# A new order for the opening of a diffusion-transformer step: modulation, first norm and second tile

### Which function is being tuned?

```python
def rmsnorm(x, g):
    xf = x.astype(jnp.float32)
    y = xf * lax.rsqrt(jnp.mean(xf * xf, axis=-1, keepdims=True) + EPS)
    return (y * g.astype(jnp.float32)).astype(x.dtype)

def ada_mod(cvec, w, b):
    m = jax.nn.silu(cvec) @ w + b
    return m.reshape(*cvec.shape[:-1], N_MOD, D_MODEL)      # N_MOD 9, D_MODEL 1024

def modulate(x, g, shift, scale):
    return rmsnorm(x, g) * (1 + scale[..., None, :]) + shift[..., None, :]

def swiglu(h, w_gu, w_down):
    g, u = jnp.split(h @ w_gu, 2, axis=-1)
    return (jax.nn.silu(g) * u) @ w_down

def ffn_sublayer(x, mod, i, g, w_gu, w_down):
    shift, scale, gate = mod[..., 3 * i, :], mod[..., 3 * i + 1, :], mod[..., 3 * i + 2, :]
    return x + 0.5 * gate[..., None, :] * swiglu(modulate(x, g, shift, scale), w_gu, w_down)
```

### What was edited?

The eight scale blocks now come one after the other, without squares between them. P0's squares follow them in the list; they are summed by TensorE, which multiplies each squared chunk by the matrix of ones and accumulates in one bank, so that VectorE has no part in them and `stat` of P0 sends nothing. The load of P1 stands after the second shift block rather than after all of them, and the weight conversions wait for that same block rather than the fourth. P1's squares, statistics and modulation stand behind the FFN's blocks 0, 1 and 2 of P0 rather than 1 to 4. The small lambda computation moves from ahead of P0's modulation to behind block 4.

```diff
--- before.py
+++ after.py
@@ -123,22 +123,24 @@
     add(("ldx", "P0"))
     for c in range(8):
         put([ada([1])[c]])
-        add(("sq", "P0", 0, c))
+    put(sqs("P0", 0, 0, 8))
     put(stat("P0", 0))
     for c in range(8):
         put([ada([0])[c]])
-    add(("lam",))
-    add(("ldx", "P1"))
+        if c == 1:
+            add(("ldx", "P1"))
     put(mods("P0", 0, 0, 8))
     for j in range(5):
         put([("G", "P0", j), ("U", "P0", j)])
-        if j in (1, 2):
-            put(sqs("P1", 0, 4 * j - 4, 4 * j))
-        if j == 3:
+        if j == 0:
+            put(sqs("P1", 0, 0, 8))
+        if j == 1:
             put(stat("P1", 0))
             put(mods("P1", 0, 0, 4))
+        if j == 2:
+            put(mods("P1", 0, 4, 8))
         if j == 4:
-            put(mods("P1", 0, 4, 8))
+            add(("lam",))
     for j in range(5):
         put([("G", "P1", j), ("U", "P1", j)])
     side = spread(NJ, ada([2]), 6)
@@ -402,6 +404,10 @@
     return it[0] in ("K", "Q", "Vg", "Vd") and (it[0][0] != "V" or not is_sample(it[1]))
 
 
+def on_pe(it):
+    return it[1:3] == ("P0", 0)
+
+
 def signals(it, rt=None):
     k = it[0]
     if k == "init":
@@ -412,10 +418,12 @@
         return {"dot": 2}
     if k == "adaf":
         return {"af": 2 if it[1] % 3 == 0 else 4}
+    if k == "sq" and on_pe(it):
+        return {"sq": 1, "sp": 1}
     if k == "sq":
         return {"sq": 1, "ns": 1} if it[3] else {"sq": 1}
     if k == "stat":
-        return {"st": 1}
+        return {} if on_pe(it) else {"st": 1}
     if k == "rs":
         return {"ln": 1, "rs": 1}
     if k == "mod":
@@ -615,6 +623,9 @@
                     b = held.pop(key)
                     ring.append(b)
                     owner[b] = (RELEASED_BY[k], self.at[RELEASED_BY[k], key])
+            elif k == "sq" and on_pe(it):
+                self.bank[it] = ring[0]
+                self.bank_free[it] = [owner[ring[0]]] if ring[0] in owner else []
             elif k in RELEASED_BY:
                 b = ring.popleft()
                 if k in ("stat", "F3"):
@@ -929,7 +940,11 @@
                 else:
                     pe.wait_ge("ot", ot_done(TILES[t].src))
                 proj(PSB[plan.bank[it]], wview(ld.slot), f % 2, TILES[t].ot, "o", it[3], it[4])
-            elif k == "stat":
+            elif k == "sq" and on_pe(it):
+                pe.wait_ge("ini", 3)
+                pe.wait_ge("sq", at["sq", it])
+                e.matmul(PSB[plan.bank[it]], ONESF[:, :], SQ[:, it[3] % 2, :], start=(it[3] == 0), stop=(it[3] == 7)).then_inc(S["sp"], 1)
+            elif k == "stat" and not on_pe(it):
                 pe.wait_ge("ini", 3)
                 pe.wait_ge("ns", b4["ns"])
                 e.matmul(PSB[plan.bank[it]], ONESF[:, :], NS[:, :], start=True, stop=True).then_inc(S["st"], 1)
@@ -1070,12 +1085,16 @@
                     act.wait_ge("xr", at["xr", ("O", t, c)])
                 else:
                     act.wait_ge("xr", at["xr", ("D", t, c)])
-                if b4.get("sq", 0) >= 2:
-                    act.wait_ge("ns", b4["ns"] if c % 8 in (0, 1) else b4["ns"] - (1 if c > 2 else 0))
+                act.wait_ge("sp", c - 1 if on_pe(it) else 8)
+                if b4.get("sq", 0) >= 2 and not on_pe(it):
+                    act.wait_ge("ns", b4.get("ns", 0) if c % 8 in (0, 1) else b4["ns"] - (1 if c > 2 else 0))
                 e.activation(SQ[:, c % 2, :], XT[TILES[t].x][:, c, :], AF.Square).then_inc(S["sq"], 1)
             elif k == "rs":
                 act.wait_ge("ini", 3)
-                act.wait_ge("st", at["st", ("stat",) + it[1:]])
+                if on_pe(it):
+                    act.wait_ge("sp", 8)
+                else:
+                    act.wait_ge("st", at["st", ("stat",) + it[1:]])
                 act.wait_ge("mt", b4.get("mt", 0))
                 act.wait_ge("fm", b4.get("fm", 0))
                 e.activation(RSTD[:, :], PSB[plan.bank[("stat",) + it[1:]]], AF.Ln, scale=1.0 / D, bias=EPSC[:, 0:1]).then_inc(S["ln"], 1)
@@ -1242,7 +1261,7 @@
                                                in1=GAINS[:, 8 * n:8 * n + 8], op0=ALU.add, op1=ALU.mult).then_inc(S["af"], 1)
                     if m % 3 == 2:
                         e.tensor_scalar(GT[:, g, 8 * n:8 * n + 8], MOD[:, g, 8 * m:8 * m + 8], 1.0 if n == 1 else 0.25, None, ALU.mult).then_inc(S["af"], 1)
-            elif k == "sq":
+            elif k == "sq" and not on_pe(it):
                 c = it[3]
                 if c == 1:
                     dve.wait_ge("st", b4.get("st", 0))
@@ -1529,7 +1548,7 @@
         def cast_w(loads):
             for ld in loads:
                 if ld.first:
-                    pool.wait_ge("dot", at["dot", ("ada", 0, 3)])
+                    pool.wait_ge("dot", at["dot", ("ada", 0, 1)])
                     if ld.free:
                         pool.wait_ge(*ld.free)
                     pool.wait_ge("wb%d" % ld.slot, ld.val - 16)
```

### What does the profiler show before the change?

One profiled execution on the slowest core, in us unless ns is written; L12 is line 12 of the kernel. 1 busy time (PEld: TensorE's weight loads), 2 busy tenths in 40 slices (PEclk: granted clock), 3 DMA queues, 4 the chain that ended last, 5 costly groups with the idle time before them and its releaser, 6 DMA issues.

```text
span 3658.4 us, 49542 instructions; the slowest of 8 cores (3612.5 to 3658.4 us)
## 1 busy us (share of the span) xinstructions
PE 3305.7 (90%) x15748; PEld 1388.4 (38%) x15748; DVE 2327.5 (64%) x2742; ACT 2059.5 (56%) x2584; POOL 80.1 (2%) x137
## 2 busy tenths in 40 slices
PE   1898799899999999998999899898999889998998
PEld 0343344444444444443333333333333333333343
DVE  6456378765366566555467677766676777666643
ACT  2213353454445354343377888787787878787631
POOL 0000100000000000000000000000000000000000
PEclk9999899999999999998889999999999999999999
DMA  8788968647654878765533334233433334232443
GB/s 216 157 213 227 231 214 278 185 142 217 193 169 138 227 195 230 188 211 164 157 118 104 108 103 159 93 116 97 145 99 112 102 110 148 90 108 90 142 150 115
DMA packets 144396, 572.68 MB, mean 157 GB/s; under 512 B 16624, under 2 KB 24304, under 8 KB 139760
## 3 DMA queue, kind: packets, MB, share of 16 engines
q1 hardware_dynamic: 128800, 491.57, 41.6%
q0 software_dynamic: 15344, 77.93, 11.1%
HBM read 542.50 MB, written 90.51 MB: 173 GB/s over the span
## 4 chain that ended last, share of the span: by engine, by line
PE 63%; DVE 11%; issue 9%; ACT 8%; DMA 8%; SPq 1%; DVEq 0%; ACTq 0%; POOL 0%; POOLq 0%
PE PSA L897 29%; PE PSA L920 12%; PE PSA L1040 10%; PE PSA L1021 6%; ACT RG L1155 4%; DVE RG L1391 2%; DMA s_in<-WR 2%; DMA RG<-rope 2%; DMA RG<-w_ada 1%; DVE FIN L1376 1%; PE PSA L962 1%; DVE PSA L1228 1%; PE PSA L1048 1%; DVE TH L1271 1%; PE PSA L935 1%
## 5 line engine op out<-in xcount | busy, mean ns | idle before, releaser
L897 PE MATMUL PSA<-HB,WR 128*128 128x512 bf16 x6800 | 1605.9, 388 | 114.3 <-ACT HB L1090 45.8
L1155 ACT ACTIVATE RG<-PSA 128x1024 bf16<-128x1024 f32 x1152 | 1112.2, 1024 | 301.6 <-PE PSA L1021 259.4
L897 PEld LDWEIGHTS PSA<-HB,WR 128*128 128x128 bf16 x6800 | 670.3, 99 | 978.9 <-issue 279.1
L1391 DVE TENSOR_TENSOR RG<-RG 128x2048 f32<-128x2048 f32 x272 | 622.3, 2288 | 11.7 <-DVE RG L1391 0.5
L1040 PE MATMUL PSA<-RG 128*128 128x512 bf16 x2304 | 605.2, 386 | 13.9 <-DVE FIN L1316 11.8
L920 PE MATMUL PSA<-HID,DR 128*128 128x512 bf16 x2640 | 606.3, 381 | 6.9 <-DVE FIN L1323 3.2
L1271 DVE SCALAR_TENSOR_TENSOR TH<-TH,PSA 128x512 f32<-128x512 f32 x352 | 240.7, 684 | 397.8 <-ACT TH L1096 397.5
L1021 PE MATMUL PSA<-QTS,RG 64*128 64x512 bf16 x2304 | 388.2, 385 | 85.8 <-ACT RG L1155 81.6
L1096 ACT ACTIVATE TH<-PSA 128x512 f32<-128x512 f32 x352 | 208.7, 597 | 314.9 <-PE PSA L897 306.0
L920 PEld LDWEIGHTS PSA<-HID,DR 128*128 128x128 bf16 x2640 | 258.8, 98 | 328.6 <-issue 27.7
L1278 DVE TENSOR_TENSOR HID<-TH,PSA 128x512 bf16<-128x512 f32 x330 | 226.6, 687 | 128.6 <-PE PSA L897 97.0
(11 more groups left out here) (115 smaller groups left out, 1721.8 us busy)
## 6 DMA issues: line engine op xcount, KB each, us to landing
WR<-s_gu SPq DMA_DIRECT2D x308, 512.0 KB, 4.4
DR<-s_dn SPq DMA_DIRECT2D x112, 704.0 KB, 4.5
RG<-w_ada SPq DMA_DIRECT2D x72, 512.0 KB, 5.6
RG<-s_kt SPq DMA_DIRECT2D x96, 384.0 KB, 3.7
WR<-s_in SPq DMA_DIRECT2D x65, 512.0 KB, 6.1
RG<-s_vg SPq DMA_DIRECT2D x48, 576.0 KB, 3.9
RG<-s_vd SPq DMA_DIRECT2D x48, 384.0 KB, 3.3
XB<-xs SPq DMA_DIRECT2D x7, 2048.0 KB, 15.2
```

Of the source, the lines that this page charges most:

```text
L897: ins = e.matmul(dst, W[:, kc, half * 128:half * 128 + 128], HB[:, h, kc, :], start=(kc == 0), stop=(kc == 7))
L1155: e.activation(PT[s % NPT][:, 1024 * h:1024 * h + 1024], PSA[:, 2 * h:2 * h + 2, :].rearrange("p b n -> p (b n)"), AF.Exp, scale=0.125).th ...
L1391: e.tensor_tensor(out=ACC, in0=ACC, in1=PT[s % NPT], op=ALU.add).then_inc(S["ac"], 1)
```

### How long did it take before?

| what | value |
|---|---|
| median of three runs | 3649.34 us (lowest 3645.48) |
| the profiled execution: own time | 3659.95 us |
| its span on the slowest core (core 1) | 3658.4 us |
| spans of all cores | 3612.5 to 3658.4 us |
| busy: TensorE / VectorE / ScalarE | 90% / 64% / 56% |
| chain of work that ended last: TensorE / VectorE / issue / ScalarE / DMA | 63% / 11% / 9% / 8% / 8% |
| first product of the first projection begins | 75.37 us |
| tile P1's first product begins | 107.89 us |

### What happened to the run time?

Change in run time: -0.43%.

The changed kernel took 3645.64 us (median of 22 runs), the kernel before 3651.22 us (median of 22). The ratio of the two is 0.9957, with a 95% interval of 0.9937 to 0.9977: 15.7 us faster (8.4 to 23.0), within 2%. The medians also hold executions in which one die was disturbed, which the ratio leaves out; in the profile of one experiment, the one with the requests put back, the second die was disturbed, so that run is read on cores 0 to 3.

The account below looks back on a forecast made before the run. TensorE was taken as the limit after the opening, transfers as the opening's floor. Gains of 21 us at most and most of 10.95 us were not added but capped at 20; 17 us taken gave 3632 us, range 3615 to 3648.

Parts of the forecast that it names:

- two gains: Opening: up to 21 us before TensorE's first product, and most of TensorE's 10.95 us idle for P1's modulated chunks.
- a floor: Opening's transfers: 80 us of DMA work, packed without gaps, ends some 20 us sooner and no more.
- 21 us at most before TensorE's first product: VectorE in the opening: 14.46 us wait, 4.8 us for seven additions and 1.6 us for lambda go away.
- Lets it go on with blocks already landed: Scale blocks: VectorE no longer stands still 14.46 us for the first running sum, whose squares' tile had not landed.
- P1's earlier load and norm should take away most of the gap: TensorE idled 10.95 us for P1's modulated chunks; the 84 products behind took 20.37 us; most of this should go.
- The two gains do not add up, because the transfers set a floor: Whole opening: transfers cap both gains together at some 20 us, of which 17 us were taken.
- partly at a lower clock: TensorE behind the gap ahead of P1: its 84 products took 20.37 us, partly at a lower clock.
- The way to a slower end: About 3665 us if earlier conversions delayed shift blocks and P1's load, TensorE waited at P1's statistics and later clocks fell.

Follow-up runs that it names:

- the requests put back: Changed kernel with P1's load behind all eight shift blocks and weight conversions waiting for the fourth shift block; ratio to the kernel before 0.995 (0.9927 to 0.9973).

### Why was the prediction right, and which step of it was wrong?

The main cause of the outcome is that VectorE no longer stands still in the middle of the scale blocks. Its first addition for P0 waited 14.46 us on the slowest core for squares of a tile that had not landed, while blocks of `w_ada` behind it in its list were ready. With the squares summed by TensorE, so that VectorE had neither the wait nor the additions, and nothing else changed, the FFN's first product came at 61.9 us instead of 74.5 and the down projection began 12.1 us sooner (medians over the cores), of 20.5 us for the whole change. The forecast was 17 us; the ratio of 0.9957 (0.9937 to 0.9977) is 15.7 us. That the two lie so close is in part luck: two gains were taken too high, and a floor that the runs do not show was set against them.

The Trainium skill's page "TensorE: Matmul & The Clock Gate", section "Architectural detail: the array is 16× 32×32, not 1× 128×128", says that ScalarE's and VectorE's queues are strictly first in, first out. The trace agrees: behind the addition that waited 14.46 us VectorE did nothing else, and with no addition in its list, the rest as before, it went on through the same blocks with a single wait of 5.03 us behind the first of them.

- **"21 us at most before TensorE's first product": an upper bound that came to 15.** The sum was 14.46 us of stall, 4.8 us of additions and 1.6 us of lambda. The slowest cores' rows give 14.46 less 4.91, which is 9.6 us, because VectorE now waited 4.91 us for the next late block of `w_ada`; 4.2 us for the seven additions, each of which held the next operation up by 0.60 us; 1.6 us for lambda; less 0.5 us for a later start. That is 14.9, and 75.37 less 60.48 is 14.9.

- **"Lets it go on with blocks already landed": right, but the credit to the new order was not needed.** The new order of the scale blocks and the sums on TensorE remove the same wait. The order alone brought 6.4 us at the first product, the sums alone 12.6, since they also remove the additions, which with the order alone stood as one burst of 6.2 us. With P0's squares put back between the scale blocks of the changed kernel, still summed by TensorE, the first product came at 60.4 us (59.3 in the changed kernel).

- **"P1's earlier load and norm should take away most of the gap": half right.** TensorE's gap ahead of P1 fell from 10.95 to 3.23 us, but the wait for P1's running sum grew from 1.44 to 4.76 us, which the prediction had named without a price (the statistics held up by the burst of squares). From the first product to P1's it took 33.2 us before and 29.6 after (medians): 3.6 us. The earlier load's part in it is small: with P1's load and the weight conversions asked for 5 to 7 us later, P1's squares waited 0.7 to 1.9 us for the load and P1's first product came 1.9 us later. In the kernel before, P1's squares had not waited for the load.

- **"The two gains do not add up, because the transfers set a floor": this step failed.** The prediction packed 80 us of transfers without gaps and let nothing end more than 20 us sooner. Transfers did end some 15 us sooner. But the forecast took its size from that floor, and TensorE waited for no transfer at all in the first 130 us of the changed kernel, and for 0.2 us before. The two parts nearly add up: the sums alone bring 12.1 us at the down projection, and P1's earlier load, norm and weight conversions with the moved lambda bring 5.4 alone, together 17.5 of the 20.5. What sets the first product's start is mostly VectorE's work: 16 blocks of two dot products, about 2.29 us a block or 36.6 us, out of the 42.7 us from its first block to the end of the shift blocks.

  Transfers cost the opening 4.91 us there, for one late `w_ada` block. On the slowest cores the `w_ada` blocks took a median of 12.2 us to land instead of 7.5 in the first 130 us, but the earlier conversions are not the main reason. These were issued from 39.66 us on, and the blocks asked for between 15 and 38 us already took 13.4 us, with SyncE's queue alone filling the DMA engines. On the sharing of the DMA engines, the Trainium skill's page "DMA: Bandwidth & Descriptors", section "Issuing engines are not separate DMA queues", says that transfers started by different engines run on the same 16 engines and interleave. The trace agrees: from 44 to 60 us SyncE's queue took 56.0% of the engines' time and GpSimd's 46.5%.

- **P1's products "partly at a lower clock": right, and a term that was not priced.** The 84 products that the prediction took for P1's are only those up to the edge of that view; the row goes on to 624. From P1's first product to the down projection it took 137.0 us before and 134.7 after (medians), 2.4 us, because behind the shorter gap the granted clock mostly did not fall; the rows stand in the last section. With either part of the change alone it took 136.9 and 136.4, so this gain came in full only with both. This and the scatter of the opening by 1 to 2 us may be the 3 us that the parts lack of the whole; that was not settled.

- **The way to a slower end, at about 3665 us with the shift blocks held up by the earlier conversions, did not come.** The eight shift blocks took VectorE 18.5 us, without a wait. From the down projection to the end it took 3394.8 us before and 3391.7 after (medians), so nothing of the head start was given back that can be seen, though the cores' times for this lie up to 46 us apart; whether the 15.7 us at the end are a little less than 20.5 the interval (8.4 to 23.0) can't tell.

So the size was right to a couple of us and the stall rightly named, but the limit wrongly: the total was cut for a floor of transfers, where the true cuts were one more late block and P1's own chain of sum, statistics and modulation. The gains of 21 and nearly 11 us came to 14.9 and 3.6.

### What carries over to other kernels?

An engine that works through one list in order loses ready work behind an item that waits for a late load; look in the trace for idle time that ends with a small side operation, and move that operation to an engine with nothing to do or behind the ready work. One of the two is enough, and the one that also takes the work away pays more. A DMA share near 1 is no proof that transfers set the end: look at what the waits of the engines behind them end with, and delay a request to see what it costs. Where requests hang on an engine's progress, a change that speeds the engine up moves the requests too.

### What did the runs show of the hardware?

A gap of 3.23 us and one of 2.04 us ahead of P1 had different prices. Windows of 2 us on core 0, then on core 2, of the changed kernel (the number ahead of the last two is the granted clock):

```profile
89.00:91.00 2.00, 0.66 (x3) 0.39 (x5) 0.59 (x2) 2.00 (x4) 0.00 (x0) 1.00 0.00 0
91.00:93.00 2.00, 2.00 (x6) 0.69 (x6) 1.70 (x3) 0.11 (x1) 0.00 (x0) 0.51 0.00 0
93.00:95.00 2.00, 2.00 (x8) 0.75 (x7) 1.34 (x5) 0.58 (x2) 0.00 (x0) 0.64 0.00 0
```

```profile
89.00:91.00 2.00, 1.25 (x6) 0.61 (x7) 0.69 (x1) 1.58 (x3) 0.00 (x0) 1.00 0.00 0
91.00:93.00 2.00, 2.00 (x11) 0.89 (x10) 1.77 (x3) 0.00 (x0) 0.00 (x0) 1.00 0.00 0
93.00:95.00 2.00, 2.00 (x11) 0.93 (x10) 1.38 (x7) 0.74 (x2) 0.54 (x1) 1.00 0.00 0
```

On core 0, TensorE had been idle for 3.23 us until 90.28 us; the granted clock fell to 0.51, the 1.2 GHz level, until about 94 us, and from P1's first product to the down projection it took 136.37 us. On core 2, after 2.04 us of idling, it stayed at 1.00 (2.4 GHz), and the same stretch took 134.68 us. Core 3, after 3.30 us of idling, paid the same price as core 0 (136.36 us); the other five, after shorter gaps, took 134.7 us. Before, with a gap of 10.9 us on every core, it took 137.0. The Trainium skill's page "TensorE: Matmul & The Clock Gate", section "What's actually happening", says that an idle array is throttled to half its clock and that activity releases it; the trace agrees, with 0.51 behind the longer gap. Behind the 3.23 us it fell only once TensorE was at work again, a cost that a view of idle time does not show; in the gap of 10.95 us before the change it fell within the gap, to a mean of 0.69 between 100 and 105 us.
